# Moving two channel tiles of a depthwise convolution from VectorE to GpSimd

**Trace summary.** The page is one execution under the profiler, slowest core; times in us unless marked ns, Lnnn a source line. Parts: engine busy times, 40 slices in busy tenths (PEclk is TensorE's granted clock), DMA queues, the critical chain, the costliest instruction groups (busy, mean ns, idle before and its releaser), DMA issues.

```text
span 2402.9 us, 33875 instructions
## 1 busy us (share of the span) xinstructions
PE 2230.9 (93%) x13850; PEld 1832.4 (76%) x13850; DVE 1304.9 (54%) x1750; ACT 788.9 (33%) x1106; POOL 327.7 (14%) x228
## 2 busy tenths in 40 slices
PE   6999888899899999999999979999988897999996
PEld 4877777778787878888888768888876575888885
DVE  4578798887654446444443354444226835444423
ACT  4345222225433223333322333332223443323221
POOL 0100442130343310100000120000011212000001
PEclk8999899999899999999999979999997986999998
DMA  3232011112111123322232312223221111222321
GB/s 139 82 115 79 28 54 41 45 50 79 36 41 41 54 71 137 122 96 96 96 108 93 105 53 96 96 96 108 96 85 44 36 59 45 97 96 96 111 94 40
DMA packets 54901, 189.68 MB, mean 79 GB/s; under 512 B 6144, under 2 KB 6400, under 8 KB 54784
## 3 DMA queue, kind: packets, MB, share of 16 engines
q1 hardware_dynamic: 51904, 182.75, 22.6%
q10 hardware_dynamic: 2880, 5.24, 0.6%
HBM read 178.53 MB, written 9.44 MB: 78 GB/s over the span
## 4 chain that ended last, share of the span: by engine, by line
PE 77%; DVE 13%; issue 6%; ACT 2%; DMA 1%; SPq 0%; POOL 0%; DVEq 0%; ACTq 0%; POOLq 0%
PE pg L571 65%; PE pC L746 3%; PE pB L602 2%; DVE cpad L1490 2%; DVE w_lo L1446 1%; DVE x L1928 1%; DVE a_lo L1471 1%; PE pB L746 1%; PE pC L609 1%; PE pB L609 1%; DVE oT L1490 1%; DVE sacc L1600 1%; DVE cacc L1490 1%; ACT w_hi L1020 1%; DVE hb L1924 1%
## 5 line engine op out<-in xcount | busy, mean ns | idle before, releaser
L571 PE MATMUL pg<-a_hi,w_hi 128*128 128x512 f32 x1904 | 770.6, 405 | 49.5 <-DVE a_lo L1471 36.2
L571 PE MATMUL pg<-a_hi,w_lo 128*128 128x512 f32 x1904 | 763.8, 401 | 0.0
L571 PE MATMUL pg<-a_lo,w_hi 128*128 128x512 f32 x1904 | 761.9, 400 | 0.0
L1446 DVE TENSOR_TENSOR w_lo<-w_raw,w_hi 128x1024 fp32r<-128x1024 f32 (+3 forms) x299 | 389.1, 1301 | 458.8 <-ACT w_hi L1020 458.7
L1020 ACT ACTIVATE w_hi<-w_raw 128x1024 fp32r<-128x1024 f32 (+3 forms) x299 | 329.6, 1102 | 669.1 <-PE pg L571 648.0
L571 PEld LDWEIGHTS pg<-a_hi,w_hi 128*128 128x128 f32 x1904 | 366.5, 192 | 142.3 <-issue 31.4
L571 PEld LDWEIGHTS pg<-a_hi,w_lo 128*128 128x128 f32 x1904 | 366.6, 193 | 78.4 <-issue 1.3
L571 PEld LDWEIGHTS pg<-a_lo,w_hi 128*128 128x128 f32 x1904 | 367.1, 193 | 74.2 <-issue 0.7
L2073 POOL TENSOR_TENSOR acc<-acc,sq 128x512 f32<-128x512 f32 x64 | 95.1, 1486 | 1368.3 <-ACT sq L1037 1367.4
L571 PE MATMUL pg<-h_hi,w_hi 128*128 128x512 f32 x528 | 208.0, 394 | 0.0
L571 PE MATMUL pg<-h_hi,w_lo 128*128 128x512 f32 x528 | 207.0, 392 | 0.0
(11 more groups left out here) (323 smaller groups left out, 2379.0 us busy)
## 6 DMA issues: line engine op xcount, KB each, us to landing
w_raw<-in_w_gu SPq DMA_DIRECT2D x132, 512.0 KB, 3.3
w_raw<-in_w_in SPq DMA_DIRECT2D x74, 512.0 KB, 3.3
w_raw<-in_w_dn SPq DMA_DIRECT2D x48, 704.0 KB, 4.0
spill_g<-tmp ACTq DMA_DIRECT2D x16, 256.0 KB, 2.0
w_raw<-in_w_co SPq DMA_DIRECT2D x8, 512.0 KB, 3.6
w_raw<-in_w_do SPq DMA_DIRECT2D x8, 512.0 KB, 3.8
w_raw<-in_w_wo SPq DMA_DIRECT2D x8, 512.0 KB, 4.1
w_raw<-in_w_pg SPq DMA_DIRECT2D x8, 512.0 KB, 6.8
```

What stands on the lines that cost most here:

```text
L571: ins = pe.matmul(dst, w_of(w, n % 2, k), b(k), start=first and q == 0, stop=last and q == len(todo) - 1)
L1446: dve.tensor_tensor(w_lo[:, n % 2, 0:c], w_raw[:, n % 4, 0:c], w_hi[:, n % 2, 0:c].bitcast(F32), ALU.subtract).then_inc(S("w_lo"), 1)
```

**Timings so far.**

| | us |
|---|---|
| median of three runs | 2404.14 |
| the profiled execution | 2404.79 |
| its span on the core | 2402.9 |
| mean granted TensorE clock | 0.949 of full speed |

**Reference program.**

```python
h = rms_norm(x, g_mix[i])
proj = h @ w_in[i]
...
c = glu_a * jax.nn.sigmoid(glu_b)
c = depthwise_conv(c, conv_dw_w[i]) + conv_dw_b[i]      # 31 taps over positions, per channel
c = jax.nn.silu(layer_norm(c, conv_ln_g[i], conv_ln_b[i]))
y_conv = c @ w_conv_out[i]
...
qkv = jax.nn.silu(depthwise_conv(jnp.concatenate([q, k, v], axis=-1), qkv_conv_w[i]))   # 5 taps
...
o_fwd = gated_delta_rule(q, k, v, g[:, :, 0], beta[:, :, 0])
o_bwd = rev(gated_delta_rule(rev(q), rev(k), rev(v), rev(g[:, :, 1]), rev(beta[:, :, 1])))
```

**Change tried.** Tiles 0 and 7 of the long convolution leave VectorE. `TAPS` now holds tiles 1 to 6 alone, 186 taps instead of 248, and the table `TAP` is cut from 47 to 33 taps a round. GpSimd gets the two tiles, between `adds(1)` and round 0. It has no fused multiply-add there: the first tap of a tile is a `tensor_scalar`, and each other one is a product of the shifted view with the weight broadcast along the positions, and an addition, so 61 instructions a tile and 122 in all. Products go to `oT[:, 4]` and `oT[:, 5]` in turn. An addition waits for its product and for the addition before it.

```diff
-        TAPS = [(t, j) for pair in ((1, 2), (3, 4), (5, 6), (0, 7)) for j in range(CK) for t in pair]
+        TAPS = [(1 + 2 * pr + i, j) for pr in range(KT // 2 - 1) for j in range(CK) for i in range(2)]
...
-        TAP = [2, 4, 0] + [1, 2] * 2 + [2, 3] * 3 + [0, 4, 5, 6, 5]
+        TAP = [0, 3, 0] + [0, 2] * 2 + [0, 3] * 3 + [0, 3, 4, 5, 5]
...
             pool.wait_ge(S("in_c"), 16)
             adds(1)
 
+            for q, t in enumerate((0, KT - 1)):
+                ev_wait(pool, ("gla", t))
+                for j in range(CK):
+                    src, w = cpad[:, t, j:j + T], vec[:, t, len(VEC) + j:len(VEC) + j + 1]
+                    y, b = csum_in(t), oT[:, HH + j % 2]
+                    if j == 0:
+                        pool.tensor_scalar(y, src, w, v("conv_b", t), ALU.mult, ALU.add).then_inc(S("ptap"), 1)
+                        continue
+                    wait(pool, "ptap", q * CK + j - 2)
+                    pool.tensor_tensor(b, src, w.to_broadcast([P, T]), ALU.mult).then_inc(S("pprod"), 1)
+                    pool.wait_ge(S("pprod"), q * (CK - 1) + j)
+                    pool.wait_ge(S("ptap"), q * CK + j)
+                    pool.tensor_tensor(y, y, b, ALU.add).then_inc(S("ptap"), 1)
             for R in range(4):
...
             pool.wait_ge(S("tap"), len(TAPS))
+            pool.wait_ge(S("ptap"), 2 * CK)
```

More of the change, by code:

```diff
@@ L1481, in taps @@
                     src, w = cpad[:, t, j:j + T], vec[:, t, len(VEC) + j:len(VEC) + j + 1]
-                    y = csum_in(t)
                     if j == 0:
                         ev_wait(dve, ("gla", t))
-                        if 3 <= t < KT - 1:
+                        if t >= 3:
                             dve.wait_ge(S("tap"), TAPS.index((t - 2, CK - 1)) + 1)
-                        ins = dve.tensor_scalar(y, src, w, v("conv_b", t), ALU.mult, ALU.add)
+                        ins = dve.tensor_scalar(cslot(t), src, w, v("conv_b", t), ALU.mult, ALU.add)
                     else:
                         dve.wait_ge(S("tap"), TAPS.index((t, j - 1)) + 1)
-                        ins = dve.scalar_tensor_tensor(y, src, w, y, ALU.mult, ALU.add)
+                        ins = dve.scalar_tensor_tensor(cslot(t), src, w, cslot(t), ALU.mult, ALU.add)
                     ins.then_inc(S("tap"), 1)
```

**Estimate beforehand.** TensorE, busy for 93% of the span, was taken as the bound, with VectorE becoming it before round 0. 2404.8 + 66 - 25 = 2445.8 us, less 0.65 for the median: 2445 us; 8-in-10 range 2412 to 2472 us.

**Outcome.** The kernel now needs 1.5% more time.

The changed kernel takes 2438.85 us (median of four runs, 2438.17 to 2440.64) against 2404.01 us for the kernel before (four runs): a ratio of 1.0152, with a 95% interval of 1.0139 to 1.0166. By the medians that is 34.8 us slower, by the ratio 36.5; the forecast was 2445 us, 41 us slower. The profiled execution of the changed kernel took 2442.74 us, its span 2441.0 us.

The account below looks back on a forecast made before the run.

Parts of the forecast that it names:

- The mechanism: VectorE instructions with two SBUF operands and GpSimd instructions take turns; a 0.744 us tap takes about 1.7 us beside GpSimd.
- The rival that the engines hardly meet: Before round 0 nothing is delayed and the gain of 25 us stands: 2379 us, down to 2366; chance 0.07.
- the sum: Whole forecast: profiled 2404.8 us, plus 66 before round 0, less 25 in rounds 0 to 3, giving 2445.8 us.
- GpSimd's work: Two tiles' taps on GpSimd from 90.15 us, before round 0: 144 us alone, 197 us with VectorE beside it.
- The delay: Round 0 starts later because VectorE, held up by turns with GpSimd, becomes the bound: 66 us, ends 36 and 80.
- The balance: Equation before round 0 for time lost in turns by VectorE and GpSimd: 1.49 s = 144 + 0.40 s, 65 us later.
- half of the old idle time: Case before round 0 where VectorE keeps half its idle time for round trips to TensorE and ScalarE: 74 us later.
- dearer rival: TensorE's idle gaps lower its clock and round trips stay: delay 80 to 90, gain 15, 2465 to 2480 us; chance 0.13.
- the third rival: VectorE wins the turns, GpSimd ends at 319 us and round 0's `ls` wait 60 us: 2440 us; chance 0.08.
- The gain: Rounds 0 to 3 shorten by 25 us: 18 of `ub` waits, 7 of clock; ends 12 and 38.8.
- its check from the other side: Before round 0, shared resource needs 230 us in a stretch of 162, so some 60 us are missing.
- The dear product: Case before round 0 where GpSimd's product costs as much as its addition: 159 us of work alone, delay 72 us.

**Why the prediction was right, and where a step missed.**

- *The mechanism* held: instructions with two SBUF operands on VectorE and GpSimd's reading ones take turns, read beforehand from two rows of round 0. The rival that the engines hardly meet is ruled out, and the memsets show that neither a busy nor a writing GpSimd is enough. That the two exclude each other for their whole length, as the prediction has the rule, the traces do not bear out: from 98.06 to 101.19 an addition, a product and two taps got done in 3.13 us, which one behind the other would take 3.8 us at their lengths alone, and in the run with `tensor_scalar` a tap ran to its end in 0.74 us within a product. The measurement decides; the sum itself used the measured periods.
- *GpSimd's work.* Predicted 197 us with VectorE beside it, measured 191.5 (92.58 to 284.07). A first tap was put at 1 us and is 0.77; the product at 1.04 alone is 1.03 to 1.04 where VectorE is absent.
- *The delay*, 66 us in the sum, was 71.0. This term was under-sized by 5 us. The balance without any idle time gave 65, with half of the old idle time 74 in 191 us of GpSimd's work, and it is this second form that came: 73.9 us in 191.5. VectorE still waited some 10 us in that stretch, and TensorE waited longest for the reciprocal behind a head's taps, a round trip that the balance did not have. The prediction named only `w_lo`. It had the lower clock ahead of round 0 (0.83 instead of 0.92) only in its dearer rival; as VectorE was the bound while the delay arose, the clock's part in it is likely small, but no run separates it.
- *GpSimd is free before round 0*: 284 us against 326, so the third rival, GpSimd late for `ls`, did not occur.
- *The gain*, 25 us in the sum, was 33.8; this step missed most. The sum had 18 us of waits and 7 of clock; TensorE's idle time fell by 21.6 us and its busy time by 12.2. Of the 20.3 us of waits on `ub`, 18.8 went, as said. The `ls` waits, expected to stay, fell from 5.8 to 3.9. The clock was priced at 11 us, from the difference to rounds 4 to 7, and taken to come back by 7, and it came back whole: 1.00 in the stretch, the 2.4 GHz level throughout, against 0.95, with parts at 1.2 GHz, before.
- *The sum*: the delay was 5 us larger and the gain 9 us larger than forecast, which made +39 us (1.7 us are in both terms) of the predicted +41 in the profiles, and +34.8 in the timed runs. The two errors partly cancelled; that the net is nearer than its terms is luck.
- *Two loose numbers* of the prediction do not enter the sum: its check from the other side, 230 us in a stretch of 162, leaves 68 us missing and not 60, and the dearer rival begins at 2469 us by its own terms and not at 2465.
- *The dear product.* The Trainium skill, GPSIMD Engine Reference, section "3.1 Elementwise — side-by-side cycle accounting", has about 2.6 cycles an element for a `tensor_tensor`; for 512 elements at 1.2 GHz that is 1.11 us, an estimate by that page. Measured alone, the addition is 1.27 to 1.29 us and the broadcast product 1.03, so the one figure for both does not hold here. The delay of 72 us that the prediction worked out for a product as dear as the addition is near the measured 71.0 by chance: the product's price from the row was right, and the missing microseconds lay elsewhere.

**What to carry to other kernels.**

An idle GpSimd is no spare VectorE: while it reads SBUF, each of its instructions can take a turn from VectorE's two-operand ones. The 62 taps' worth of work on GpSimd made VectorE busy for 91.9 us longer, some 1.5 us a tap, to relieve it of 0.67 us a tap, and that was bearable only as far as VectorE was idle. This is for a tap made of two instructions, a product and an addition; whether GpSimd could do it in one, no run here shows. Before work is moved to another engine, ask in which gap it stands: here moving taps within VectorE's own queue, away from the instruction that TensorE waits for, gave 18 us without any of the cost. Idle time summed over a stretch is an upper bound of the room in it, as a small instruction at the end of a round trip (the reciprocal) is delayed long before the sum is used up.

**What the runs showed of the hardware.**

- Over some 190 us GpSimd and VectorE alternate one for one wherever both have an instruction that reads two operands from SBUF at hand: taps of 0.744 us alone at 1.636 on average, GpSimd additions of 1.27 to 1.29 us alone at 1.63, broadcast products of 1.03 us at 1.50. One turn of each takes 1.56 to 1.57 us together, some 0.3 us less than their two lengths alone (1.28 or 1.03, and 0.744).
- 122 memsets of 128x1024 on GpSimd (0.965 us each) leave VectorE's two-operand instructions at 745 to 752 ns, and lengthen its `tensor_scalar` from 481 to 1004 ns while they run.
- GpSimd's `tensor_scalar` with a multiply alone took 2.0 us beside VectorE and 1.56 at the least, that with a multiply and an add, which reads an unshifted view, 1.97 and 0.76 us; beside the slow one VectorE ran two taps, at 1.17 and 0.74 us.
- The matmuls that open round 0 took 3.80 us at a granted clock of 0.50 and 2.06 us at 1.00, and a step of the gated input 17.9 us at 0.81 and 14.7 at 1.00, with the same program.
